# Mixer steps inside a dense step, and compression with two taps in one product

## The diff under test

In `spread`, a dense step of six kinds now stands in the plan twice, first as `("h",) + st` and then as `st`, and mixer steps may follow either. TensorE does the first four products (five of `y`'s eleven) at the first and the rest at the second; the other engines see the sum only at the second. In the compression the weight tile holds 128 rows (two taps of 64 channels) and 16 blocks of 256 columns, instead of the 64 rows twice and 32 blocks. The tokens' tile has a copy moved by one token in rows 64 to 127, for each group of heads. The weights' load and their casts are half as large, and the list of casts that GpSimd works off is spaced anew. Offsets such as `pos[...] + 12`, which place loads in the DMA queue's program, are unchanged and count positions of the new plan.

```diff
+HALVED = ("u", "v", "y", "pf", "pt", "wo")
...
@@ -294,11 +297,13 @@
     total_m = sum(c for _, c in mixer)
     out, at, done = [], 0, 0.0
     for st in dense:
-        out.append(st)
-        done += ROOM.get(st[0], 0.0) / total_d
-        while at < len(mixer) and sum_until(mixer, at) / total_m < done:
-            out.append(mixer[at][0])
-            at += 1
+        parts = (("h",) + st, st) if st[0] in HALVED else (st,)
+        for part in parts:
+            out.append(part)
+            done += ROOM.get(st[0], 0.0) / total_d / len(parts)
+            while at < len(mixer) and sum_until(mixer, at) / total_m < done:
+                out.append(mixer[at][0])
+                at += 1
     return out + [m[0] for m in mixer[at:]]
...
-    cw1_d = din("cmp_w1", [2, 128, 32 * 256])
+    cw1_d = din("cmp_w1", [2, 128, 16 * 256])
     cw2_d = din("cmp_w2", [128, 2, 3 * 64])
-    pe_d = din("cmp_pe", [64, 2, 32])
+    pe_d = din("cmp_pe", [128, 2, 16])
...
-    cw1b_d = scratch("cw1b", [2, 128, 32 * 256])
...
@@ -460,8 +465,8 @@
         att = ar.off
         cap = total - 64
         ac = Arena(nc, att, cap)
-        cw1 = [ac.alloc(f"cw1_{i}", [128, 32, 256], BF16) for i in range(2)]
-        kvc = [ac.alloc(f"kvc{i}", [128, T], BF16) for i in range(2)]
+        cw1 = [ac.alloc(f"cw1_{i}", [128, 16, 256], BF16) for i in range(2)]
+        kvc = [ac.alloc(f"kvc{i}", [128, 2, T], BF16) for i in range(2)]
...
@@ -630,7 +635,7 @@
             return "summed", (("pt", s, b, st[-1], 2) if ff == 0 else ("v", 1, s, b, NF - 1, 1))
 
 
-        casts = [("cw1", kv, q) for kv in range(2) for q in range(4)] + [("w2", 0, q) for q in range(3)] + [("w13", f) for f in range(11)]
+        casts = [("cw1", kv, q) for kv in range(2) for q in range(2)] + [("w2", 0, q) for q in range(3)] + [("w13", f) for f in range(11)]
...
@@ -645,7 +650,7 @@
         for n in (1, 2):
             pool_at.setdefault(pos[w2_units[n - 1][2]], []).append(("w2", n))
         vs = [st for st in plan if st[0] == "v" and st[1] == 0 and st[2:4] != (0, 0)]
-        turns = [vs[4 * n] for n in range(11)] + [vs[88 + 44 * n // 29] for n in range(29)]
+        turns = [vs[6 * n] for n in range(7)] + [vs[88 + 44 * n // 29] for n in range(29)]
         for c, v in zip(casts, turns):
...
@@ -716,7 +721,7 @@
                         if nu // 2 >= 2:
                             later(pos[st] + 1.2, "kwload", st[1], nu)
         for kv in range(2):
-            later(pos[turns[4 * kv + 6]] + 2, "cw1", kv)
+            later(pos[turns[2 * kv + 3]] + 2, "cw1", kv)
...
+            begun = {st[1:] for st in plan if st[0] == "h"}
             pe.wait_ge("ident_in", 0)
             for st in plan:
+
+                early = st[0] == "h"
+                st = st[1:] if early else st
                 k = st[0]
+                full = 11 if k == "y" else 8
+                lo = full // 2 if st in begun and not early else 0
+                hi = full // 2 if early else full
                 if k in ("u", "v"):
                     _, ff, s, b, f, h = st
                     n, sl = wgt13(st)
-                    d = free_bank(st)
-                    for i in range(4):
-                        pe.wait_ge(*hT_event(ff, s, b, 4 * h + i))
-                    pe.wait_ge(*w13_ready(n))
-                    for q in range(8):
+                    d = dense[bank[st]] if lo else free_bank(st)
+                    if not lo:
+                        for i in range(4):
+                            pe.wait_ge(*hT_event(ff, s, b, 4 * h + i))
+                        pe.wait_ge(*w13_ready(n))
+                    for q in range(lo, hi):
                         ins = e.matmul(d[:, :], lhsT=w13[sl][:, 0 if k == "u" else 1, q, :], rhs=hT[:, q, h * 512:(h + 1) * 512],
                                        start=(q == 0), stop=(q == 7))
-                    ins.then_inc(*pe.inc("summed", st))
+                    if not early:
+                        ins.then_inc(*pe.inc("summed", st))
                 elif k == "y":
                     _, ff, s, b, fs, i, dh = st
                     n = w2_of["f", ff, s, b, fs]
-                    d = free_bank(st)
-                    pe.wait_ge("product", ("v", ff, s, b, 11 * fs + 10, i // 4))
-                    for q in range(3):
-                        pe.wait_ge(*w2_ready(n, q))
-                    for c in range(11):
+                    d = dense[bank[st]] if lo else free_bank(st)
+                    if not lo:
+                        pe.wait_ge("product", ("v", ff, s, b, 11 * fs + 10, i // 4))
+                        for q in range(3):
+                            pe.wait_ge(*w2_ready(n, q))
+                    for c in range(lo, hi):
                         ins = e.matmul(d[:, :], lhsT=aT[:, c, i * 128:(i + 1) * 128], rhs=w2[c // 4][:, c % 4, dh * 512:(dh + 1) * 512],
                                        start=(c == 0), stop=(c == 10))
-                    ins.then_inc(*pe.inc("summed", st))
+                    if not early:
+                        ins.then_inc(*pe.inc("summed", st))
                 elif k in ("nt", "wt"):
...
-                            for j in range(32):
-                                ins = e.matmul(pp[:, kv, hc:hc + 1], lhsT=cw1[kv][0:64, j, hc * 128:(hc + 1) * 128], rhs=pe_t[0:64, kv, j:j + 1],
-                                               start=(j == 0), stop=(j == 31))
+                            for j in range(16):
+                                ins = e.matmul(pp[:, kv, hc:hc + 1], lhsT=cw1[kv][:, j, hc * 128:(hc + 1) * 128], rhs=pe_t[:, kv, j:j + 1],
+                                               start=(j == 0), stop=(j == 15))
                     ins.then_inc(*pe.inc("scored", st))
                 elif k == "ca":
                     _, s, kv, hc = st
@@ -857,11 +880,10 @@
                         pe.wait_ge(*ev)
                     pe.wait_ge(f"cw1_in{kv}", s)
                     pe.wait_ge(f"kvc_in{kv}", s)
-                    for j in range(32):
-                        for g in range(2):
-                            r = slice(g * 64, g * 64 + 64)
-                            ins = e.matmul(pp[:, g, 0:127], lhsT=cw1[kv][r, j, hc * 128:(hc + 1) * 128], rhs=kvc[kv][r, j:j + 16 * 126 + 1:16],
-                                           start=(j == 0), stop=(j == 31))
+                    for g in range(2):
+                        for j in range(16):
+                            ins = e.matmul(pp[:, g, 0:127], lhsT=cw1[kv][:, j, hc * 128:(hc + 1) * 128],
+                                           rhs=kvc[kv][:, g, 2 * j:2 * j + 16 * 126 + 1:16], start=(j == 0), stop=(j == 15))
                     ins.then_inc(*pe.inc("scored", st))
                 elif k == "cc":
...
@@ -1731,7 +1753,7 @@
                     e.dma_start(out=mt[tts[st]][:], in_=mix_d[s, t * 128:(t + 1) * 128, :]).then_inc(*sp.inc(f"mt_in{tts[st]}", st, 16))
                 elif k == "cw1":
                     kv = op[1]
-                    for q in range(4):
+                    for q in range(2):
                         sp.wait_ge(f"cast{cast_n['cw1', kv, q] % 4}", ("cw1", kv, q))
                     e.dma_start(out=cw1[kv][:].rearrange("p j m -> p (j m)"), in_=cw1b_d[kv]).then_inc(*sp.inc(f"cw1_in{kv}", 0, 16))
                 elif k == "att":
@@ -1742,7 +1764,11 @@
                             sp.wait_ge("mixn_out", (s - 1, 3, 0))
                         for kv in range(2):
                             fm_wait(s, 14 + kv)
-                            e.dma_start(out=kvc[kv][:], in_=fm_d[s, 14 + kv]).then_inc(*sp.inc(f"kvc_in{kv}", s, 16))
+                            for g in range(2):
+                                rows = fm_d[s, 14 + kv, g * 64:(g + 1) * 64, :]
+                                e.dma_start(out=kvc[kv][0:64, g, :], in_=rows).then_inc(*sp.inc(f"kvc_in{kv}", (s, g, 0), 16))
+                                e.dma_start(out=kvc[kv][64:128, g, 0:T - 1], in_=rows[:, 1:T]
+                                            ).then_inc(*sp.inc(f"kvc_in{kv}", s if g else (s, g, 1), 16))
                             if s:
                                 e.dma_start(out=cw1[kv][:].rearrange("p j m -> p (j m)"), in_=cw1b_d[kv]).then_inc(*sp.inc(f"cw1_in{kv}", s, 16))
...
@@ -1961,9 +1987,8 @@
     w["ml_gn"] = f(np.asarray(inp["ml_gn"][0])[None, :])
     cw1, pe, b1 = [], [], []
     for kv in ("k", "v"):
-        a = np.asarray(inp[f"cmp_{kv}_w1"][0], dtype=np.float32).reshape(32, 64, 256).transpose(1, 0, 2)
-        cw1.append(np.concatenate([a, a], axis=0).reshape(128, 32 * 256))
-        pe.append(np.asarray(inp[f"cmp_{kv}_pe"][0]).T)
+        cw1.append(np.asarray(inp[f"cmp_{kv}_w1"][0], dtype=np.float32).reshape(16, 128, 256).transpose(1, 0, 2).reshape(128, 16 * 256))
+        pe.append(np.asarray(inp[f"cmp_{kv}_pe"][0]).reshape(16, 128).T)
         b1.append(np.asarray(inp[f"cmp_{kv}_b1"][0]).reshape(2, 128).T)
     w["cmp_w1"] = f(np.stack(cw1))
     w["cmp_pe"] = f(np.stack(pe, axis=1))
```

(32 more changed lines are left out.)

## What the kernel has to compute

```python
def swiglu(x, w1, w3, w2):
    return (jax.nn.silu(x @ w1) * (x @ w3)) @ w2

def compress_blocks(x, pe, w1, b1, w2):
    idx = jnp.arange(n_cmp)[:, None] * CMP_STRIDE + jnp.arange(CMP_BLOCK)[None, :]
    blk = x[:, idx] + pe[:, None, :]
    flat = blk.transpose(0, 1, 3, 2, 4).reshape(B, n_cmp, G, CMP_BLOCK * Dh)
    return jax.nn.silu(flat @ w1 + b1) @ w2

def reference(x, ...):
    x = x + 0.5 * swiglu(rmsnorm(x, ffn1_norm), ffn1_w1, ffn1_w3, ffn1_w2)
    h = rmsnorm(x, mix_norm)
    x = x + hybrid_mixer(h, ...)      # w_in, mLSTM and sparse attention, w_out
    x = x + 0.5 * swiglu(rmsnorm(x, ffn2_norm), ffn2_w1, ffn2_w3, ffn2_w2)
    return rmsnorm(x, final_norm)
```

## Baseline

| what | value |
|---|---|
| time, median of 3 runs | 3221.25 us (3220.72 to 3512.85) |
| the profiled execution | 3222.24 us, its span 3220.7 us |
| spans of the eight cores | 3174.8 to 3220.7 us |
| busy: TensorE / VectorE / ScalarE / GpSimd | 2901.1 / 1575.6 / 1297.9 / 574.2 us |
| TensorE matmuls | 17888 |
| granted clock, slowest core | 0.971 |
| chain that ended last, by engine | PE 73%, DVE 7%, ACT 6%, DMA 6%, issue 6% |
| compression's products, 64 rows x 127 columns, x512 | 60.2 us busy, of one 406 ns with its latency |
| value products, 128 x 65, x3296 | 191.3 us busy, idle before them 23.6 us |
| TensorE waiting for the normed tile before a transpose | 47.2 us in 25 waits |
| PE busy and granted clock, 2000 to 2200 us | 155.0 of 200 us, 0.91 |
| PE busy and granted clock, 1200 to 1400 us | 181.9 of 200 us, 0.98 |

### Its profile

The page is one execution under the profiler, slowest core; times in us unless marked ns, Lnnn a source line. Parts: engine busy times, 40 slices in busy tenths (PEclk is TensorE's granted clock), DMA queues, the critical chain, the costliest instruction groups (busy, mean ns, idle before and its releaser), DMA issues.

```text
span 3220.7 us, 56612 instructions; the slowest of 8 cores (3174.8 to 3220.7 us)
## 1 busy us (share of the span) xinstructions
PE 2901.1 (90%) x17888; PEld 1373.1 (43%) x17888; DVE 1575.6 (49%) x3126; ACT 1297.9 (40%) x2337; POOL 574.2 (18%) x1146
## 2 busy tenths in 40 slices
PE   6998899999898889988798898979999888898998
PEld 3444444444444344444344443434444444444443
DVE  3336533562476564344664542666334554445434
ACT  3015511362243565444666521454344643445201
POOL 1001100110122333212221100232322321012000
PEclk9999999998899999999999997989999999999999
DMA  8787754552765546476353222783122422134211
GB/s 190 166 181 184 204 154 116 165 174 93 139 138 142 160 140 139 102 138 128 110 177 124 73 102 72 180 245 116 40 84 83 153 75 68 63 86 167 74 70 70
DMA packets 156808, 409.54 MB, mean 127 GB/s; under 512 B 19400, under 2 KB 75208, under 8 KB 149000
## 3 DMA queue, kind: packets, MB, share of 16 engines
q1 hardware_dynamic: 146808, 357.93, 37.2%
q0 software_dynamic: 9712, 47.99, 9.8%
HBM read 359.95 MB, written 117.49 MB: 148 GB/s over the span
## 4 chain that ended last, share of the span: by engine, by line
PE 73%; DVE 7%; ACT 6%; DMA 6%; issue 6%; SPq 2%; POOL 1%; DVEq 0%; ACTq 0%; POOLq 0%
PE dense L771 35%; PE dense L782 17%; PE dense L805 4%; ACT pt L1128 3%; PE aa L968 3%; PE dense L832 3%; PE pp L941 3%; PE dense L840 2%; PE pp L863 2%; PE xp L795 2%; PE pp L944 2%; DVE cacc L1202 1%; DVE nh L1189 1%; DMA out<-xs 1%; DMA mix<-msig 1%
## 5 line engine op out<-in xcount | busy, mean ns | idle before, releaser
L771 PE MATMUL dense<-hT,w 128*128 128x512 bf16 x5632 | 1305.9, 384 | 19.9 <-DMA w<-w13b 12.7
L771 PEld LDWEIGHTS dense<-hT,w 128*128 128x128 bf16 x5632 | 529.0, 99 | 641.6 <-issue 78.1
L1128 ACT ACTIVATE pt<-pp 128x1024 bf16<-128x1024 f32 (+4 forms) x576 | 477.5, 829 | 518.3 <-PE pp L941 270.7
L998 ACT ACTIVATE tt<-dense 128x512 f32<-128x512 f32 x352 | 210.1, 597 | 789.0 <-PE dense L771 788.0
L1143 DVE SCALAR_TENSOR_TENSOR tt<-tt,dense 128x512 f32<-128x512 f32 x352 | 241.1, 685 | 391.9 <-ACT tt L998 391.6
L1174 DVE SCALAR_TENSOR_TENSOR xs<-dense,xs 128x512 f32<-128x512 f32 x256 | 176.8, 691 | 353.9 <-PE dense L782 353.6
L1164 DVE TENSOR_TENSOR aT<-tt,dense 128x512 bf16<-128x512 f32 x352 | 242.1, 688 | 180.2 <-PE dense L771 168.6
L782 PE MATMUL dense<-w2a,aT 128*128 128x512 bf16 x1024 | 266.5, 383 | 0.1
L782 PE MATMUL dense<-w2b,aT 128*128 128x512 bf16 x1024 | 266.1, 383 | 0.0
L805 PE MATMUL dense<-hT,w 128*128 128x512 bf16 x1024 | 245.5, 391 | 15.9 <-ACT cacc L1032 12.2
L1359 DVE TENSOR_TENSOR pt<-pt,mask 128x1024 bf16<-128x1024 bf16 x224 | 143.9, 643 | 203.8 <-ACT pt L1128 200.8
(11 more groups left out here) (167 smaller groups left out, 2756.3 us busy)
## 6 DMA issues: line engine op xcount, KB each, us to landing
w<-w13b SPq DMA_DIRECT2D x154, 512.0 KB, 4.0
xs<-x SPq DMA_DIRECT2D x32, 512.0 KB, 5.5
w2b<-w2b SPq DMA_DIRECT2D x16, 1024.0 KB, 9.1
xm<-xs SPq DMA_DIRECT2D x32, 512.0 KB, 2.7
fm<-stage SPq DMA_DIRECT2D x128, 128.0 KB, 2.6
xs<-xm SPq DMA_DIRECT2D x32, 512.0 KB, 5.3
out<-xs SPq DMA_DIRECT2D x32, 512.0 KB, 3.2
w2a<-w2b SPq DMA_DIRECT2D x14, 1024.0 KB, 6.9
```

The costliest lines, as they stand in the source:

```text
L771: ins = e.matmul(d[:, :], lhsT=w13[sl][:, 0 if k == "u" else 1, q, :], rhs=hT[:, q, h * 512:(h + 1) * 512], start=(q == 0), stop=(q == 7))
L998: e.activation(out=t[:], in_=dense[bank[st]][:, :], func=AF.Tanh, scale=0.5).then_inc(*act.inc("tanhed", st))
L1128: e.activation(out=pt[n % 3][0:r, :, c0:c1], in_=pp[0:r, :, c0:c1], func=AF.Exp, scale=SC_N).then_inc(*act.inc("exped", st))
```

## A guess before measuring

The prediction took TensorE to bound the kernel, 2901 of 3221 us busy. Its terms, 65 + 5 + 30 + 4 = 104 us, with about a tenth expected to return, gave 3128 us, range 3080 to 3185.

## Timing with the edit

The kernel now needs 3.4% less time.

| | before | after |
|---|---|---|
| time, median of all four executions | 3221.71 us | 3114.43 us |
| the three that are compared | 3220.72, 3221.25, 3222.17 us | 3108.26, 3109.08, 3119.77 us |
| ratio after / before | | 0.9658, 95% interval 0.9639 to 0.9676 |
| spans of the eight cores, profiled execution | 3174.8 to 3220.7 us | 3062.7 to 3118.2 us |
| granted clock of the cores | 0.971 to 0.979 | 0.974 to 0.983 |

The kernel is 3.4% faster. In some executions, here one of each kernel (3512.85 and 3351.76 us), part of the cores ran at a lower clock and took longer; the medians of four include them, while the ratio and all comparisons behind it leave them out.

The account below looks back on a forecast made before the run.

Parts of the forecast that it names:

- The waits on the exponential: Score products on TensorE waiting for ScalarE's exponential, 109 us in 123 waits: halving leaves 35 to 45, minus 65 us.
- case for slower: Some 380 score steps with half a dense step before them wait 0.33 us each, compression gives nothing: 3240 us; chance 0.04.
- Other waits of the mixer: The mixer's other waits, on VectorE and GpSimd, should shrink by some 5 us.
- The compression: Eight compression steps each fall from 64 products to 32 of 128 rows at the same 118 ns, sparing 30 us.
- The clock: Dense products behind compression steps, 277 ns against 236: an estimated 1 us per step may come back in part, 4 us.
- What is given back: About a tenth of the 104 us sum was expected to return as waits for norms and loads.

## Looking back

### Why the prediction was right in its time and wrong in a term

The main cause of the measured outcome: score products wait less for ScalarE's exponential, because dense products now stand between every two of them. The waits fell from 109.3 us in 123 waits to 24.1 us in 53, in the traces of the slowest cores, which is 85 of the 102 us by which their span shrank (3220.7 to 3118.2 us). With the halving alone the kernel took 3116.41 us (ratio 0.967), all of the gain; with the dense steps split in the plan but no mixer step let in between, and the new compression kept, it took as long as before (ratio 1.0003, 0.9981 to 1.0025). The new compression brought nothing that these runs can tell from zero.

**The waits on the exponential: right mechanism, size too small.** The forecast was that 109 us of waits would fall by 65, since half a dense step, about 0.9 us, covers most of an average wait of 0.89 us. They fell by 85. The forecast feared that many score steps would have only half a dense step before them (some 380 in its case for slower). By the plan it is 198 of 574, as score and value steps alternate and each tends to get its own half. And where it happens the value products lie in the gap too: in one stretch of the changed kernel 1.48 us pass between two such score steps, with no wait, against 1.18 us in the kernel before of which 0.78 were idle. The 105 intervals that had nothing dense between two score steps are gone.

**Other waits of the mixer: too small.** Minus 5 us was forecast. Idle time before the value products and those of the mLSTM fell from 65.5 to 39.3 us, by 26. With the halving alone they were 35.3 us, so this comes with the halving too. The likely reason is the same, dense work while another engine prepares what the next product needs; no run tried it apart.

**The compression: this step failed.** The forecast took the 7.53 us of a compression step, divided them by its 64 products, and carried the 118 ns over to 32 products of 128 rows, for 30 us in eight steps. A step of the changed kernel takes 7.53 us, the same to the last digit shown. With the compression alone changed, the kernel took 3215.84 and 3217.85 us beside 3218.94 to 3225.20. With the 128-row products and the dense steps split, but no mixer step between the halves, the ratio to before was 1.0003. The reason is in two measurements. The 64-row products stood in pairs on different halves of the array's rows, and such a pair ran side by side: ordered so that neighbours use the same rows, the step took 13.96 us, 218 ns for each product. One product of 128 rows does what that pair did in the same time, 235 ns. And those 235 ns are neither the arithmetic nor the weights, and not the clock: with the moving operand read without its stride of 32 bytes a product took 61 ns, or 110 ns at a granted clock of 0.50, and the kernel's three executions 3047.70 to 3084.27 us. The change doubled the rows of a product, while its columns' stride was the limit. The forecast's own case for slower had priced a 128-row product at 236 ns; it should have been the likeliest case. The trace had a sign of it: two score products of 64 rows by 256 columns fill 0.28 us on the timeline together (at 1308.97 us), and the list of product groups gives 281 ns as the mean of one of them. Two that together take no longer than one ran at the same time.

```profile
L944 PE MATMUL pp<-qt,kw 64*128 64x256 bf16 x112 | 16.0, 281 | 2.3 <-ACT pt L1128 2.3
```

The Trainium skill, page "TensorE: Matmul & The Clock Gate", section "Part 3: Packing small matmuls", says that matmuls on different row groups of the array run concurrently. By that rule the trace agrees: 7.53 us for the pairs against 13.96 us on the same rows. The Trainium skill, page "SBUF — State Buffer", section "Door 1: The DMA port swizzle", says that reads are at full rate only while successive accesses fall into the same line of 16 bytes, which for bf16 allows a stride of up to 8 elements. The stride here is 16 elements, and the runs agree in direction: 235 ns with it, 61 ns without. No run tried a stride in between.

**The clock: seen, but not won by the new form.** The forecast allowed 4 us because dense products behind a compression step were slow, 277 ns against 236. The comparison was too mild, as each row includes the last product's latency of 384 ns: without it they are (6.64 - 0.384) / 23 = 272 and (1.89 - 0.384) / 7 = 215 ns, or 1.4 us for 24 products where the forecast had 1. The slowness is real and hangs on the strided products. In the changed kernel the granted clock falls from 0.99 to 0.50 in the middle of such a step, with TensorE busy throughout, and 24 dense products behind it took 6.89 us; once the stride was gone they took 5.34 us. But with the stride kept nothing came back.

Busy time of TensorE still fell, from 2901.1 to 2887.9 us. The products for the compression's bias, 128 before and 64 after, are 1.7 us of that. The rest goes with the halving, as the kernel with the halving alone was busy for 2889.0 us. The clock has a part in it: on the slowest core it was 0.969 to 0.973 in the executions of the kernel before, 0.974 to 0.976 with the halving alone, and 0.974 and 0.971 with the compression alone. If busy time went by the clock alone, 0.971 to 0.975 would be worth 11.9 us. That is an upper estimate, since between two cores of the kernel before a clock of 0.979 instead of 0.971 went with 11.3 us less (2889.8 against 2901.1), where the same working gives 23.7. What the remainder is, and which stretch gains the clock, stays open.

**What is given back: half in size, and only in part where forecast.** About a tenth, 10 us, was forecast to return as waits for norms and loads. Idle time before the dense products and their transposes grew from 127.1 to 146.1 us, by 19. It shows in waits on the mixer's output (13.2 to 20.6 us), on the convolution's accumulator (12.2 to 18.6) and on VectorE (3.0 to 10.7), and with the halving alone in the same three (18.8, 18.6 and 11.7). The first is a load; as it was 13.2 to 16.1 us in four kernels with no mixer step between halves, only a few of its microseconds are sure. Norms, at 47.2 before and 42.1 after, were not among them.

In sum: forecast 65 + 5 + 34 less 10, 94 us; measured on the slowest cores about 82 less idle before score products, 26 before other mixer products, 13 less busy, and 19 given back, 102 us. The compression and the clock fell short by 21 us and 9 us more were given back, while the mixer's waits shrank by 39 us more than forecast. The median of 3114.43 us came out 14 us from the forecast 3128 us. The errors had opposite signs, and that they nearly cancelled was luck.

### What to carry to other kernels

Where a short step needs a bank back from another engine, look for the places where two such steps stand next to each other, and split the long steps around them: here half a step, about 0.9 us, in such gaps took away 85 of 109 us of waits. Before dividing a row's time by its count, compare the mean of one with the time that two fill on the timeline; if they are equal, the two ran side by side. Merging such a pair gave nothing here. Before making a product taller, ask what sets its length: here it was how its columns are read, and laying the tokens out so that the 127 columns are neighbours would be worth some 50 us more, an estimate from the ratios 0.966 with the stride and 0.950 without it (interval 0.9423 to 0.9577). It leaves out what such a layout costs, which was not tried.

### What the runs showed of the hardware

- A moving operand of 127 bf16 columns at a stride of 32 bytes took 218 ns with 64 rows and 235 ns with 128 rows, or with two 64-row products on different halves of the array. Without stride the product of 128 rows took 61 ns.
- The length of the strided step does not go by TensorE's clock. It was 7.53 us in every case, in five kernels, and in the changed kernel 18 of its products fell into 3.70 us at a granted clock of 0.99 and 18 into 3.60 us at 0.50. The step without stride took 3.51 us at 0.50 and 1.95 us at 1.00.
- The strided products lower the clock, although TensorE counts as busy: it fell from 0.99 to 0.50 inside such a step, and stayed at 1.00 in four steps that read without stride. In a fifth, behind a wait of 3.74 us for a load, it was 0.50.
- Splitting a sum over a bank into two stretches, with other products into other banks between them, has no cost in the rows: four products take 1.02 to 1.04 us and eight 1.89 us, and each row includes the last product's latency of 384 ns.
